# A chunked recurrence: inverse begun with blocks of four, far triangle applied to the half solution

### What does this kernel compute?

```python
def wkv7_scan(r, decay, k, v, a, b, s0, reverse, return_y):
    def step(s, inp):
        rt, wt, kt, vt, at, bt = inp
        sa = jnp.einsum('bhvk,bhk->bhv', s, at)
        s = s * wt[:, :, None, :] + sa[..., None] * bt[:, :, None, :] + vt[..., None] * kt[:, :, None, :]
        y = jnp.einsum('bhvk,bhk->bhv', s, rt) if return_y else None
        return s, y
    s_fin, ys = lax.scan(step, s0, xs, reverse=reverse)
...
    for d, reverse in enumerate((False, True)):
        s_c, yc = wkv7_scan(r_c, dc, kc, vr_c, ac, bc, s0, reverse, with_ctx_out)
        _, yl = wkv7_scan(r_l, dl, kl, vr_l, al, bl, s_c, reverse, True)
```

### What does the change do?

The first mask keeps blocks of four (`quad0`), and `N4` takes the same blocks out of `AbT`. Two products follow Horner's rule, I + N(I + N(I + N)): `Z1` and `x1`, with the unit matrix added in `Zm1` and `xa1`. `tX0` with its copy `XT0` is left out. For the far triangle, `Nf` masks `AbT`; `T` applies it to the half solution `U`, `Te` copies it out, and `U1` applies the half inverse `XTf` and adds to `U`. `tL`, `L`, `far` and `FT` are left out. `XT` holds `N4` at first.

```diff
 SCAN_STEP = {
     "pe": (
-        ("R1b", 0), ("an", 1), ("ab", 1), ("U0", 0), ("tX0", 1), ("Z1", 1), ("U1", 0), ("x1", 1),
-        ("rows", 1), ("Z2", 1), ("tX1", 1), ("dS1", 0), ("dS2", 0), ("x2", 1), ("lora", 2),
+        ("R1b", 0), ("an", 1), ("ab", 1), ("U0", 0), ("Z1", 1), ("T", 0), ("x1", 1),
+        ("rows", 1), ("U1", 0), ("Z2", 1), ("tX1", 1), ("dS1", 0), ("dS2", 0), ("x2", 1), ("lora", 2),
...
-        ("vnT", 1), ("y3", 0), ("xt4", 1), ("tL", 1), ("R1a", 1), ("far", 1),
+        ("vnT", 1), ("y3", 0), ("xt4", 1), ("R1a", 1),
     ),
     "dve": (
-        ("X0", 1), ("Zm1", 1), ("xa1", 1), ("Zm2", 1), ("xa2", 1), ("Sadd", 0), ("Smul", 0),
+        ("X0", 1), ("N4", 1), ("Zm1", 1), ("xa1", 1), ("Zm2", 1), ("xa2", 1), ("Sadd", 0), ("Smul", 0),
...
-        ("Ark", 1), ("Aak", 1), ("yd", 0), ("XTf", 1), ("al", 2), ("FT", 1), ("rt", 2),
+        ("Ark", 1), ("Aak", 1), ("yd", 0), ("XTf", 1), ("al", 2), ("Nf", 1), ("rt", 2),
     ),
     "act": (
-        ("R1", 0), ("AbT", 1), ("U", 0), ("XT0", 1), ("ArbT", 1), ("U1e", 0), ("rowe", 1),
+        ("R1", 0), ("AbT", 1), ("U", 0), ("ArbT", 1), ("Te", 0), ("rowe", 1), ("U1e", 0),
...
-        ("Ev", 2), ("L", 1), ("kf", 2),
+        ("Ev", 2), ("kf", 2),
...
 # TensorE
                 if runs("an", near):
-                    needs(pe, ("al", near), ("bt", near), ("FT", near - 1))
+                    needs(pe, ("al", near), ("bt", near), ("XTf", near - 1))
...
-                if runs("tX0", near):
-                    needs(pe, ("X0", near), ("L", near - 1))
-                    signal(turned(3, 0, pairs_of(W["X"])), "tX0", near)
                 if runs("Z1", near):
-                    needs(pe, ("X0", near), ("AbT", near))
-                    signal(product(2, 0, B, A, whole(W["AbT"], B), whole(W["X"], B)), "Z1", near)
-                if runs("U1", now):
-                    needs(pe, ("U", now), ("FT", now))
-                    signal(product(1, 1, B, B, split(W["FT"], B), split(W["U"], B), clear="no"), "U1", now)
+                    needs(pe, ("X0", near), ("N4", near))
+                    signal(product(2, 0, B, B, whole(W["XT"], B), whole(W["X"], B)), "Z1", near)
+                if runs("T", now):
+                    needs(pe, ("U", now), ("Nf", now))
+                    signal(product(3, 1, B, A, whole(W["Nf"], B), split(W["U"], B)), "T", now)
                 if runs("x1", near):
-                    needs(pe, ("Zm1", near), ("XT0", near))
-                    signal(product(2, 0, A, B, whole(W["XT"], A), split(W["Z"], A)), "x1", near)
+                    needs(pe, ("Zm1", near))
+                    signal(product(2, 0, B, B, whole(W["XT"], B), whole(W["Z"], B)), "x1", near)
...
+                if runs("U1", now):
+                    needs(pe, ("Te", now))
+                    signal(product(1, 1, A, B, whole(W["XTf"], A), split(W["T"], A), clear="no"), "U1", now)
...
-                if runs("tL", near):
-                    needs(pe, ("AbT", near), ("vn", near))
-                    signal(turned(3, 0, pairs_of(W["AbT"])), "tL", near)
...
-                if runs("far", near):
-                    needs(pe, ("L", near), ("XTf", near))
-                    signal(product(2, 0, A, B, whole(W["L"], A), whole(W["XTf"], A)), "far", near)
...
 # VectorE
+                if runs("N4", near):
+                    needs(dve, ("AbT", near), ("XTf", near - 1))
+                    signal(dve.tensor_tensor(pairs4("XT"), pairs4("AbT"), masks("quadT"), ALU.mult), "N4", near)
                 if runs("Zm1", near):
                     needs(dve, ("Z1", near))
-                    signal(dve.tensor_tensor(both4("Z"), pair4(2), masks("levelT", 0), ALU.mult), "Zm1", near)
+                    signal(dve.tensor_tensor(pairs4("Z"), pair4(2), unit_blocks(), ALU.add), "Zm1", near)
                 if runs("xa1", near):
-                    needs(dve, ("x1", near), ("X0", near))
-                    x = W["X"].rearrange("p (s q n) -> p q s n", q=2, n=64)
-                    signal(dve.tensor_tensor(x, x, pair4(2), ALU.add), "xa1", near)
+                    needs(dve, ("x1", near))
+                    signal(dve.tensor_tensor(pairs4("X"), pair4(2), unit_blocks(), ALU.add), "xa1", near)
...
-                if runs("FT", near):
-                    needs(dve, ("far", near), ("U1", near - 1))
-                    signal(dve.tensor_tensor(both4("FT"), pair4(2), masks("farT"), ALU.mult), "FT", near)
+                if runs("Nf", near):
+                    needs(dve, ("AbT", near), ("T", near - 1))
+                    signal(dve.tensor_tensor(pairs4("Nf"), pairs4("AbT"), masks("farT"), ALU.mult), "Nf", near)
...
 # ScalarE
-                if runs("XT0", near):
-                    needs(act, ("tX0", near), ("XTf", near - 1))
-                    signal(act.activation(both("XT"), pair(3, 0), ACT.Copy), "XT0", near)
...
-                if runs("U1e", now):
-                    needs(act, ("U1", now))
-                    signal(act.activation(both("U"), pair(1, 1), ACT.Copy), "U1e", now)
+                if runs("Te", now):
+                    needs(act, ("T", now))
+                    signal(act.activation(both("T"), pair(3, 1), ACT.Copy), "Te", now)
...
+                if runs("U1e", now):
+                    needs(act, ("U1", now))
+                    signal(act.activation(both("U"), pair(1, 1), ACT.Copy), "U1e", now)
...
-                if runs("L", near):
-                    needs(act, ("tL", near), ("far", near - 1))
-                    signal(act.activation(both("L"), pair(3, 0), ACT.Copy), "L", near)
```

More of the change, by code:

```diff
@@ L53 @@
 _at = 0
-for _name, _w in (("strict", 256), ("incl", 256), ("pair0", 256), ("levelT", 4 * 256), ("farT", 256), ("seg", 512)):
+for _name, _w in (("strict", 256), ("incl", 256), ("quad0", 256), ("quadT", 256), ("levelT", 3 * 256), ("farT", 256), ("seg", 512)):
     SCANC[_name] = (_at, _w)
@@ L965, in program @@
         SCAN = ("sg", "a", "P", "Ev", "kd", "alrt0", None, "alrt1", None, "alrt2", None, "bt", "X", "XT", "Z", "AbT",
-                "L", "FT", "AakT", "ArkT0", "ArkT1", "ArbT0", "ArbT1", "Ei", None, "R1", "S1")
+                "T", "Nf", "AakT", "ArkT0", "ArkT1", "ArbT0", "ArbT1", "Ei", None, "R1", "S1")
         SCAN_RING = ("XTf", "vN", "U", "S0", "bkN0", None, "bkN1", None)
@@ L1013, in masks, with pairs4, unit_blocks @@
             return C(name, i * 256, 256).rearrange("p (s n) -> p s n", n=64).unsqueeze(1).broadcast_to([P, 2, 4, 64])
+        def pairs4(name):
+            return W[name].rearrange("p (s q n) -> p q s n", q=2, n=64)
+        def unit_blocks():
+            return C("ident2", 0, 64).unsqueeze(1).unsqueeze(1).broadcast_to([P, 2, 4, 64])
         def by(name, d):
@@ L1211, in rwkv_pe @@
                 if runs("tX1", near):
-                    needs(pe, ("xa1", near), ("XT0", near))
+                    needs(pe, ("xa1", near), ("vn", near - 1))
                     signal(turned(3, 0, pairs_of(W["X"])), "tX1", near)
@@ L1471, in rwkv_dve @@
                     needs(dve, ("an", near), ("Z4", near - 1))
-                    signal(dve.tensor_tensor(W["X"].rearrange("p (s q n) -> p q s n", q=2, n=64), pair4(2), masks("pair0"), ALU.mult),
+                    signal(dve.tensor_tensor(W["X"].rearrange("p (s q n) -> p q s n", q=2, n=64), pair4(2), masks("quad0"), ALU.mult),
                            "X0", near)
+                if runs("N4", near):
+                    needs(dve, ("AbT", near), ("XTf", near - 1))
+                    signal(dve.tensor_tensor(pairs4("XT"), pairs4("AbT"), masks("quadT"), ALU.mult), "N4", near)
                 if runs("Zm1", near):
                     needs(dve, ("Z1", near))
-                    signal(dve.tensor_tensor(both4("Z"), pair4(2), masks("levelT", 0), ALU.mult), "Zm1", near)
+                    signal(dve.tensor_tensor(pairs4("Z"), pair4(2), unit_blocks(), ALU.add), "Zm1", near)
                 if runs("xa1", near):
-                    needs(dve, ("x1", near), ("X0", near))
-                    x = W["X"].rearrange("p (s q n) -> p q s n", q=2, n=64)
-                    signal(dve.tensor_tensor(x, x, pair4(2), ALU.add), "xa1", near)
+                    needs(dve, ("x1", near))
+                    signal(dve.tensor_tensor(pairs4("X"), pair4(2), unit_blocks(), ALU.add), "xa1", near)
                 if runs("Zm2", near):
                     needs(dve, ("Z2", near))
-                    signal(dve.tensor_tensor(both4("Z"), pair4(2), masks("levelT", 1), ALU.mult), "Zm2", near)
+                    signal(dve.tensor_tensor(both4("Z"), pair4(2), masks("levelT", 0), ALU.mult), "Zm2", near)
                 if runs("xa2", near):
@@ L1499, in rwkv_dve @@
                     needs(dve, ("Z3", near))
-                    signal(dve.tensor_tensor(both4("Z"), pair4(2), masks("levelT", 2), ALU.mult), "Zm3", near)
+                    signal(dve.tensor_tensor(both4("Z"), pair4(2), masks("levelT", 1), ALU.mult), "Zm3", near)
                 if runs("aa", ahead):
```

(15 more changed lines are left out.)

### What does the profiler show before the change?

How to read it: one execution, slowest core, us unless ns; L and a number is a source line. 1 busy time by engine, 2 the same in 40 slices (tenths; PEclk the granted TensorE clock), 3 DMA queues, 4 the chain that set the end, 5 groups by cost and what they waited for, 6 DMA issues and landing times.

```text
span 1566.1 us, 31896 instructions
## 1 busy us (share of the span) xinstructions
PE 1429.3 (91%) x14033; PEld 823.4 (53%) x14033; DVE 768.4 (49%) x1441; ACT 402.9 (26%) x898; POOL 206.7 (13%) x220
## 2 busy tenths in 40 slices
PE   7999999999999999979899997984999898998986
PEld 4446567664645545758788885452333232332322
DVE  4977546555235736656677666474132132122124
ACT  3220054632100015535555553011100000000002
POOL 1200013100001110023343354110000000000000
PEclk9999999999999997989999999995999999999998
DMA  7566330501401111000000001634999999999992
GB/s 284 182 216 230 144 122 8 172 1 41 176 27 54 54 54 55 1 30 4 4 4 4 4 4 56 268 132 170 399 425 430 427 426 428 427 426 428 428 428 102
DMA packets 50730, 284.99 MB, mean 182 GB/s; under 512 B 3992, under 2 KB 7320, under 8 KB 37792
## 3 DMA queue, kind: packets, MB, share of 16 engines
q1 hardware_dynamic: 47168, 270.41, 42.8%
q0 software_dynamic: 2704, 10.18, 1.8%
q10 hardware_dynamic: 720, 2.36, 0.4%
HBM read 276.63 MB, written 6.29 MB: 181 GB/s over the span
## 4 chain that ended last, share of the span: by engine, by line
PE 75%; issue 10%; DVE 10%; ACT 2%; POOL 2%; DMA 1%; SPq 0%; DVEq 0%; POOLq 0%; ACTq 0%
PE PS L1334 15%; PE PS L1120 8%; PE PS L1354 7%; PE PS L733 5%; PE PS L1718 4%; PE PS L1651 4%; PE PS L598 3%; PE PS L579 3%; PE PS L1138 3%; PE PS L563 3%; PE PS L1372 3%; DVE arena L2168 2%; PE PS L701 2%; PE PS L695 2%; PE PS L769 2%
## 5 line engine op out<-in xcount | busy, mean ns | idle before, releaser
L1334 PE MATMUL PS<-arena 128*64 128x512 f32 x304 | 141.2, 615 | 15.1 <-issue 15.1
L1336 PE MATMUL PS<-arena 128*64 128x512 f32 x304 | 141.3, 615 | 0.0
L781 PE MATMUL PS<-arena,ring 128*128 128x512 f32 (+1 forms) x368 | 127.6, 508 | 0.0
L733 PE MATMUL PS<-ring,arena 128*128 128x512 f32 (+1 forms) x256 | 111.5, 593 | 4.7 <-DVE arena L864 2.9
L1334 PE MATMUL PS<-ring,arena 128*64 128x512 f32 x208 | 99.7, 630 | 12.3 <-issue 11.3
L1120 PE MATMUL PS<-arena 64*64 64x64 f32 x3776 | 94.0, 224 | 10.3 <-DVE arena L1433 3.9
L781 PEld LDWEIGHTS PS<-arena,ring 128*128 128x128 f32 x368 | 69.4, 189 | 58.1 <-issue 54.3
L1336 PE MATMUL PS<-ring,arena 128*64 128x512 f32 x208 | 99.8, 631 | 0.0
L2494 DVE TENSOR_TENSOR arena<-PS,arena 64x512 f32<-64x512 f32 x32 | 22.1, 689 | 157.9 <-PE PS L1356 157.7
L655 DVE TENSOR_REDUCE arena<-PS 128x1 f32<-128x768 f32 (+4 forms) x96 | 62.7, 655 | 69.1 <-PE PS L566 25.2
L2557 DVE TENSOR_TENSOR arena<-arena,PS 64x512 f32<-64x512 f32 x32 | 33.5, 1047 | 125.6 <-ACT arena L2061 125.6
(11 more groups left out here) (383 smaller groups left out, 2684.5 us busy)
## 6 DMA issues: line engine op xcount, KB each, us to landing
arena<-exp_w_down SPq DMA_DIRECT2D x20, 2048.0 KB, 36.0
arena<-exp_w_gate SPq DMA_DIRECT2D x19, 2048.0 KB, 31.5
arena<-exp_w_up SPq DMA_DIRECT2D x19, 2048.0 KB, 35.5
ring<-exp_w_gate SPq DMA_DIRECT2D x13, 2048.0 KB, 29.6
ring<-exp_w_up SPq DMA_DIRECT2D x13, 2048.0 KB, 34.1
ring<-w_ada SPq DMA_DIRECT2D x12, 2048.0 KB, 11.6
ring<-exp_w_down SPq DMA_DIRECT2D x12, 2048.0 KB, 35.0
ring<-w_in SPq DMA_DIRECT2D x9, 2048.0 KB, 8.0
```

The lines of the kernel that those rows point to most:

```text
L733: mm = pe.matmul(bank(A, 0, n, (0, rows)), xT[:, k, first + i * P:first + i * P + rows], u[:, k, :], start=(k == 0), stop=(k == KT - 1))
L781: mm = pe.matmul(bank(b, 0, n), u[:, k, (i % 4) * P:(i % 4) * P + P], hT[:, k, t0:t0 + n], start=(k == 0), stop=(k == KT - 1))
L1334: pe.matmul(bank(c, 0, 512, (0, 64)), x, unit(u)[:, k, c * 512:c * 512 + 512], start=(n == 0 and k == 0), stop=(n == 1 and k == 3))
L1336: mm = pe.matmul(bank(c, 0, 512, (64, 128)), x, unit(u + 1)[:, k, c * 512:c * 512 + 512], start=(n == 0 and k == 0), stop=(n == 1 and k == 3))
```

### How long did it take before?

| what | value |
|---|---|
| time, median of 3 runs | 1564.95 us (1561.69 to 1570.64) |
| the profiled execution's own time | 1568.14 us |
| its span in the profile | 1566.1 us |
| TensorE (PE) matmuls busy | 1429.3 us (91%) |
| VectorE (DVE) busy | 768.4 us (49%) |
| ScalarE (ACT) busy | 402.9 us (26%) |
| PE busy from 840 to 890 us | 47.83 of 50 us |
| DVE busy from 840 to 890 us | 33.35 of 50 us |
| ACT busy from 840 to 890 us | 25.79 of 50 us |

### Faster or slower?

Slower: a run takes 1.8% more time than it did.

The changed kernel took 1591.37 us (median of 4 runs, 1589.49 to 1595.59) against 1563.93 us for the kernel before (median of 4): a ratio of 1.0177, 95% interval 1.0156 to 1.0198. It is slower by 27.4 us. Its profiled execution took 1589.49 us.

The account below looks back on a forecast made before the run. The prediction had TensorE pacing the recurrence, with each step's head a dependent chain: 20 us more in twelve heads, some 3 less in four steps, 1 more in the last, together 18 us slower: 1582 us, range 1569 to 1594.

Parts of the forecast that it names:

- the head of a step is a chain, not a load: From `ab` to `Z2`, 5.24 us before: dependent operations set its length; 1.7 us more in each of twelve heads, 20 us.
- the term that was mis-sized: Head, before `Z1`: waiting for `N4`, about 0.68 us, less some 0.3 for the missing `tX0`; 0.4 us more per head.
- The two products that keep their parity: Head: both products of Horner's rule are 0.41 us longer in the chain, 0.8 us per head.
- `U1` ahead of `Z2`: Head: `U1` now stands before `Z2` on TensorE and adds about 0.5 us per head.
- little comes back at the tail: Step's end: `ab` waits for `rt` and `Nf` replaces `FT`, so in eight steps the freed TensorE work becomes idle time.
- the steps that make no `rt`: Tails of four steps: `an` no longer waits for `FT`, 4 x 0.68, some 3 us less.
- the two more links in the last step: End of the recurrence: `T` and `Te` lengthen the last step by 1 us.

### Why was the prediction right in its direction and short in its size?

The main cause: the change saves TensorE work where TensorE waits for VectorE anyway, and lengthens the chain of dependent operations at the head of every step of the recurrence (from `ab` to `Z2` on TensorE, from `X0` to `Zm2` on VectorE). In a latent step this chain went from 5.24 to 7.50 us from `ab` to `Z2`: 0.89 us more in front of `Z1`, which waits for the new mask `N4`; 0.46 and 0.45 for the two products of Horner's rule, which now keep their parity (the half of the 128 rows that they read is also the half that they write); and 0.46 for `U1`, which now stands ahead of `Z2`. Twelve heads grew by 28.3 us, and the tails (from `XTf` to the next `X0`) gave 2.1 back. From the first `X0` to the first reduction of the output the growth is 27.0 us; the kernel's time grew by 27.4. From the first to the last `X0`, undoing Horner's rule alone brought the recurrence from 264.97 back to 244.43 us (before: 240.36) and the kernel from 1591.37 to 1573.74 us; undoing the far triangle alone, only to 258.66 us and 1582.89 us.

The prediction's first step, "the head of a step is a chain, not a load", was right. TensorE's busy time fell by 9.4 us (1429.3 to 1419.9) and the kernel took 27 us longer.

For `N4` it took the 0.68 us of a mask (`FT`), less 0.3 for the missing turn `tX0`, about 0.4 us: this is the term that was mis-sized. `Z1` starts 0.89 us later after `ab`. The 0.3 held (`Z1` had started 0.31 us after the copy `AbT` ended, 821.63 against 821.32), but `N4` took 1.05 us, with 0.15 of gaps around it. `N4` reads two operands from SBUF, and it is stretched while GpSimd works on SBUF: this line shows the duration of the twelve `N4` in ns (least, median, greatest) in the changed kernel,

```profile
L1478 DVE TENSOR_TENSOR arena<-arena x12: 693/1060/1548, 687.1 to 952.5; 128x512 f32<-128x512 f32 x12
```

and this one when `N4` takes its operand from PSUM, with GpSimd's operations still there:

```profile
L1478 DVE TENSOR_TENSOR arena<-PS,arena x12: 681/692/693, 689.9 to 941.8; 128x512 f32<-128x512 f32 x12
```

With that, `Z1` started 1.98 us after `ab` (2.08 before the change), and from its first to its last `X0` the recurrence was 13.5 us shorter (251.50 against 264.97 us), 55% of its growth, where the prediction had given `N4` 0.4 of 1.7 us. Some 2.4 of the 13.5 us are the clock of two heads (below). Where `N4` met no operation of GpSimd, in the fifth step, it took 0.69 us and the head 8.04 us instead of 8.40. `FT`, from which the 0.68 us were taken, reads PSUM; the row was of the wrong kind. The trace of the kernel before had one of the right kind: a multiplication with both operands in SBUF (`Smul`, L1494, 128x512) took 0.69 us in the median and 1.53 at most.

The two products that keep their parity were to cost 0.41 us more each: right, 0.46 and 0.45 by the starts (`Z1` to `x1` went from 1.51 to 1.97 us, `x1` to `rows` from 0.63 to 1.08). As `product` places its blocks, such a product uses only two of the four 64x64 quarters of the array, and the next product starts 0.91 us later (831.23 to 832.14) instead of 0.46 (821.63 to 822.09, where `Z1` still changed parity). The Trainium skill ("TensorEngine Tiling (Array Packing)", Key Properties) has it that different tiles work in parallel; the trace agrees, with these two numbers.

`U1` ahead of `Z2` was to cost 0.5 us: right, it starts at 835.30 and `Z2` at 835.76. With the far triangle undone, `U1` went back into the wait between `Z1` and `x1`, and the seventh head shrank from 8.40 to 7.94 us.

That little comes back at the tail was right. From `Z2` to the next `ab` the latent step takes 17.05 us, before 17.02. With `Nf` moved out of VectorE's list there, the step fell to 23.41 from 24.56 us, which shows what bound it. Over all eleven tails 2.1 us came back, where 3 were predicted for the steps that make no `rt`: the first three tails gave 0.9 each, and the next two took 0.25 more each. For the two more links in the last step 1 us was predicted; from the last `XTf` to the first reduction it took 10.21 us against 10.03.

What the prediction left out is TensorE's clock. These stretches hold the first and the third head of each kernel, cut up to 0.6 us wider than the head (stretch, length, then busy time and instructions of PE, PEld, DVE, ACT, POOL; PEclk, the granted clock as a share of the full one; DMA share and GB/s). Before:

```profile
690.78:697.50 6.72, 5.81 (x144) 4.65 (x136) 2.68 (x4) 2.33 (x5) 1.10 (x1) 0.80 0.01 2
...
733.00:739.00 6.00, 5.94 (x206) 5.15 (x196) 2.18 (x4) 3.12 (x6) 1.62 (x2) 1.00 0.02 5
```

The changed kernel:

```profile
685.59:695.30 9.71, 7.39 (x138) 6.53 (x131) 2.84 (x5) 1.32 (x3) 1.10 (x1) 0.55 0.01 2
...
731.49:740.70 9.21, 7.29 (x229) 6.66 (x222) 3.65 (x5) 2.83 (x6) 2.02 (x3) 0.81 0.01 2
```

A share under 1.00 means that part of the stretch ran at 1.2 instead of 2.4 GHz. The changed kernel's first, third and fourth heads took 9.64, 9.18 and 9.33 us, its second, at the full clock, 8.05: together 4.0 us more, although the first has no `T` and `U1`. In the kernel before, only the first was short of the full clock; without a `U1`, it took 6.11 us against 6.14 of the second.

Both kernels come into the first head at the lower level, after TensorE had waited 6.67 us. The changed kernel, that wait and the granted clock of the stretch behind it, up to `Z1`:

```profile
683.85 0.61 PE L1138 MATMUL PS<-halves 128*128 128x256 bf16 x2 [6.67 <-DVE arena L1449]
```

```profile
683.85:687.90 4.05, 2.52 (x66) 1.94 (x67) 1.38 (x2) 0.60 (x1) 2.76 (x4) 0.50 0.00 0
```

Then TensorE waited another 1.54 us for `N4` and stayed at 0.50 until 694.40. The kernel before worked on through `tX0` and `Z1` without a wait (0.51 from 689.04 to 693.60) and had the full clock for the rest of the head.

What took the clock from the third and fourth heads isn't shown. With `N4` taken from PSUM both had the full clock again (6.70 us each; the first stayed at 0.50), which points to the waits for `N4`. But with `Nf` moved behind the next `X0`, TensorE waited 2.88 us for `N4` in each of the second, third and fourth heads, longer than in the changed kernel, and only the fourth of them lost clock; and with Horner's rule undone, where there is no `N4`, the eighth head did. That third head, then that eighth:

```profile
738.50:747.60 9.10, 5.91 (x230) 5.36 (x223) 4.35 (x6) 2.90 (x6) 1.55 (x2) 1.00 0.02 4
```

```profile
834.68:842.82 8.14, 7.88 (x237) 6.89 (x238) 2.06 (x4) 4.00 (x8) 2.44 (x2) 0.79 0.01 2
```

Each kernel has one profiled execution, so how often a head loses clock isn't known.

So the prediction had the path right, one size wrong and the clock left out. Twelve heads grew by 28.3 us instead of 20: 4 us of the rest is the clock, and the other 4 is put down to `N4`, 0.89 instead of 0.4 us in the seventh step (twelve times the difference would be 5.9, but in the fifth step `N4` was not stretched, and several heads of the kernel before were longer than its seventh). At 1591.37 us the time came out near the upper end of the range of 1569 to 1594.

### What carries over to other kernels?

Before counting the work that a change takes off a busy engine, find where in the step it lies: in front of a wait for another engine it was worth nothing here, and a new link in the chain of dependent operations costs its full latency each time. (That work behind the last wait is worth its time wasn't tested.) Price a new VectorE operation by a row with the same kind of operands (SBUF or PSUM) and look at what GpSimd does at that moment. An operation that only masks a fresh result can read it from PSUM ahead of the copy; here that took 13.5 us out of the recurrence and 7.4 us off the median time.

### What did the runs show of the hardware?

A VectorE `tensor_tensor` with both operands in SBUF was done only after GpSimd's running operation was over. In a context step of the changed kernel, on VectorE:

```profile
709.20 0.69 DVE L1474 TENSOR_TENSOR arena<-PS,arena 128x512 f32<-128x512 f32 x1 [0.54 <-PE PS L1128]
710.30 1.53 DVE L1478 TENSOR_TENSOR arena<-arena 128x512 f32<-128x512 f32 x1 [0.41 <-ACT arena L1922]
```

and on GpSimd:

```profile
710.03 1.26 POOL L2694 TENSOR_TENSOR arena<-arena 128x512 f32<-128x512 f32 x1
```

GpSimd ends at 711.29 and `N4` at 711.83, 0.54 us later; in a latent step GpSimd's operation (829.30 for 1.27 us) ends at 830.57 and `N4` (830.06 for 1.05 us) at 831.11, again 0.54 later. In the kernel before, the multiplication at L1494 (940.85 for 1.52 us) ended 0.55 us after GpSimd's operation (940.55 for 1.27 us). Alone, `N4` took 0.69 us. Where VectorE was first it kept its time: `Nf` at 850.34 took 0.68 us, while a GpSimd operation issued at 850.42 took longer (two in 2.05 us, against 1.60 for the same two in the kernel before, where `FT`, which reads PSUM, stood in `Nf`'s place). The Trainium skill ("SBUF — State Buffer", Who interferes with whom) says that a VectorE instruction with two SBUF inputs contends with a GpSimd one that reads SBUF, and that the order of issue decides who blocks; the trace agrees, with these numbers, and `N4` from PSUM (692 ns in the median, with GpSimd's operations still there: at 824.99 beside one that runs from 824.86 for 1.28 us) is the exception that the page gives for one SBUF input.
